# Four gate and branch products per layer, moved from the merge into the last attention pair

### What is the reference?

```python
def hybrid_mixer(h, w_in, b_forget, sinks, rel_table, w_branch, w_out):
    proj = jnp.einsum('bsd,de->bse', h, w_in)
    qa, ka, va, qb, kb, vb, fb, qc, kc, vc, gates = jnp.split(proj, split_points, axis=-1)
    o_a = sliding_window_sink_attention(...)
    o_b = forgetting_attention(...)
    o_c = chunked_relpos_attention(heads(qc, C_HEADS), heads(kc, C_HEADS), heads(vc, C_HEADS), rel_table)
    branches = jnp.stack([o_a, o_b, o_c], axis=2)                          # (b,s,3,W)
    y = jnp.einsum('bskw,kwd->bskd', branches, w_branch)                  # (b,s,3,D)
    g = jax.nn.sigmoid(gates.reshape(b, s, N_BRANCH, D_MODEL))
    merged = jnp.sum(g * y, axis=2)
    return jnp.einsum('bsd,de->bse', merged, w_out)

def chunked_relpos_attention(q, k, v, rel_table):
    ...
        sc = jnp.einsum('bqhd,bshd->bhqs', qc, kc).astype(jnp.float32) * scale + bias
        sc = jnp.where(valid[None, None, None, :], sc, NEG_INF)
        p = jax.nn.softmax(sc, axis=-1)
        return jnp.einsum('bhqs,bshd->bqhd', p.astype(vc.dtype), vc)
```

### Which lines change?

For the merge's first block (dc = 0), token groups 0 and 1 and branches A and B (k = 0, 1), the Gate items are cut into six pieces of two matmuls each and put between the steps of C's last pair of each layer, 24 pieces over 18 steps; they use banks 6 and 7. ScalarE takes the sigmoid at the fourth piece, VectorE multiplies at the sixth. The merge leaves these four items out. The gated sums (ACC) lay in the buffer of the attention's probabilities (PT); they move to the end of the buffer W, where A's values lie, and so the clearing of A's buffers for the second layer waits for the end of the merge.

```diff
+    def early_gates(self, l):
+        self.early_us = [self.unit("wmg", l * 24 + k, 1536, k > 0) for k in range(3)]
+        for g in range(2):
+            for k in range(2):
+                tn = self.tmp()
+                yb = ybn = 0
+                for h in range(6):
+                    if h == 0:
+                        gb, gbn = self.open()
+                    elif h == 4:
+                        yb, ybn = self.open()
+                    self.put(Gate(l, 0, g, k, self.early_us[k], yb, ybn, gb, gbn, tn, g, g + 2, h))
+                    if h == 3:
+                        self.close(gb)
+                    elif h == 5:
+                        self.close(yb)
+                    yield 2
...
     def merge(self, l):
...
-                a0 = self.turn("acc", 2)
-                a1 = self.turn("acc2", 2) + 2
-                for k in range(3):
+                a0 = g % 2
+                a1 = g % 2 + 2
+                for k in range(2 if dc == 0 and g < 2 else 0, 3):
...
-                self.run_steps(self.pair_steps(l, i), self.pair_filler(l, i) if i < 7 else None,
-                               96 + (10 if l == 0 and i < 4 else 0))
+                if i < 7:
+                    self.run_steps(self.pair_steps(l, i), self.pair_filler(l, i), 96 + (10 if l == 0 and i < 4 else 0))
+                else:
+                    self.run_steps(self.pair_steps(l, i), self.early_gates(l), 48)
...
-                self.put(ZeroA(1, ("values", last_sid)))
+                self.put(ZeroA(1, ("merged", 0, 7, 3)))
...
-    ACC = PTF.bitcast(F32).rearrange("p (a t) -> p a t", a=4)
+    ACC = RR[:, 20608:24704].bitcast(F32).rearrange("p (a t) -> p a t", a=4)
...
             elif t is Gate:
-                w.wait_ge("unit", it.u)
-                bank(it.gb, it.gbn)
+                if it.h is None or it.h == 0:
+                    w.wait_ge("unit", it.u)
+                    bank(it.gb, it.gbn)
...
-                for kc in range(8):
+                for kc in range(8) if it.h is None else (2 * it.h, 2 * it.h + 1) if it.h < 4 else ():
                     i = mm(e, PS[it.gb][:, :], wg[:, kc, :], HT[:, kc, sl(it.g)], kc == 0, kc == 7)
...
-                for kc in range(4):
+                for kc in range(4) if it.h is None else (2 * it.h - 8, 2 * it.h - 7) if it.h > 3 else ():
                     i = mm(e, PS[it.yb][:, :], wb[:, kc, :], OT[it.k][:, kc, sl(it.g)], kc == 0, kc == 3)
...
-            elif t is Gate:
+            elif t is Gate and it.h in (None, 3):
                 ti = (it.tn - 1) % 4
                 w.wait_ge("gate", it.l, it.dc, it.g, it.k)
...
-            elif t is Gate:
+            elif t is Gate and it.h in (None, 5):
                 ti = (it.tn - 1) % 4
                 key = (it.l, it.dc, it.g)
```

More of the change, by code:

```diff
@@ L63 @@
 Turn = namedtuple("Turn", "gid stage l p g m bank bn")
-Gate = namedtuple("Gate", "l dc g k u yb ybn gb gbn tn a0 a1")
+Gate = namedtuple("Gate", "l dc g k u yb ybn gb gbn tn a0 a1 h")
 Out = namedtuple("Out", "l sub J g dco u half nk bank bn nxt")
@@ L370, in merge @@
         for dc in range(NCH):
-            us = [self.unit("wmg", l * 24 + dc * 3 + k, 1536, k > 0) for k in range(3)]
+            if dc == 0:
+                us = self.early_us
+            else:
+                us = [self.unit("wmg", l * 24 + dc * 3 + k, 1536, k > 0) for k in range(3)]
             for g in range(NG):
-                a0 = self.turn("acc", 2)
-                a1 = self.turn("acc2", 2) + 2
-                for k in range(3):
+                a0 = g % 2
+                a1 = g % 2 + 2
+                for k in range(2 if dc == 0 and g < 2 else 0, 3):
                     r = self.turn("mgb", 4)
@@ L378, in merge @@
                     ybn = self.bank(r)
-                    self.put(Gate(l, dc, g, k, us[k], r, ybn, 4 + r, gbn, self.tmp(), a0, a1))
+                    self.put(Gate(l, dc, g, k, us[k], r, ybn, 4 + r, gbn, self.tmp(), a0, a1, None))
         for g in range(1, NG):
@@ L461, in whole @@
             for i in range(8):
-                self.run_steps(self.pair_steps(l, i), self.pair_filler(l, i) if i < 7 else None,
-                               96 + (10 if l == 0 and i < 4 else 0))
+                if i < 7:
+                    self.run_steps(self.pair_steps(l, i), self.pair_filler(l, i), 96 + (10 if l == 0 and i < 4 else 0))
+                else:
+                    self.run_steps(self.pair_steps(l, i), self.early_gates(l), 48)
             self.flush()
-            last_sid = self.sid - 1
             us = self.merge(l)
             if l == 0:
-                self.put(ZeroA(1, ("values", last_sid)))
+                self.put(ZeroA(1, ("merged", 0, 7, 3)))
             last = self.out_norms(us, l, "o", 0, 8, "f", l)
@@ L833, in tensor @@
             elif t is Gate:
-                w.wait_ge("unit", it.u)
-                bank(it.gb, it.gbn)
+                if it.h is None or it.h == 0:
+                    w.wait_ge("unit", it.u)
+                    bank(it.gb, it.gbn)
                 wg = unit_k(it.u, 1024, 8)
-                for kc in range(8):
+                wb = unit_k(it.u, 512, 4, 1024)
+                for kc in range(8) if it.h is None else (2 * it.h, 2 * it.h + 1) if it.h < 4 else ():
                     i = mm(e, PS[it.gb][:, :], wg[:, kc, :], HT[:, kc, sl(it.g)], kc == 0, kc == 7)
[L839 to L842, removed]
-                for kc in range(4):
+                if it.h is None or it.h == 3:
+                    i.then_inc(*s_gate.up(("gate", it.l, it.dc, it.g, it.k)))
+                if it.h is None or it.h == 4:
+                    bank(it.yb, it.ybn)
+                    w.wait_ge("ot done", it.l, it.k)
+                for kc in range(4) if it.h is None else (2 * it.h - 8, 2 * it.h - 7) if it.h > 3 else ():
                     i = mm(e, PS[it.yb][:, :], wb[:, kc, :], OT[it.k][:, kc, sl(it.g)], kc == 0, kc == 3)
-                i.then_inc(*s_branch.up(("branch", it.l, it.dc, it.g, it.k), ("unit read", it.u)))
+                if it.h is None or it.h == 5:
+                    i.then_inc(*s_branch.up(("branch", it.l, it.dc, it.g, it.k), ("unit read", it.u)))
             elif t is Out:
```

### What did one profiled run look like?

The page is one execution under the profiler, slowest core; times in us unless marked ns, Lnnn a source line. Parts: engine busy times, 40 slices in busy tenths (PEclk is TensorE's granted clock), DMA queues, the critical chain, the costliest instruction groups (busy, mean ns, idle before and its releaser), DMA issues.

```text
span 2593.2 us, 46735 instructions; the slowest of 8 cores (2587.6 to 2593.2 us)
## 1 busy us (share of the span) xinstructions
PE 2463.9 (95%) x17944; PEld 1297.6 (50%) x17944; DVE 1034.5 (40%) x1815; ACT 916.7 (35%) x1198; POOL 297.8 (11%) x356
## 2 busy tenths in 40 slices
PE   3899999999999999999989899998999999999998
PEld 1456666744444444444435566676444444444443
DVE  1664434334445323132265444333444462322326
ACT  2466675542224310101143576645222261011012
POOL 3411010000002100100130100000000120000002
PEclk8999999999999999999999999999999999999999
DMA  9315322212224643333432111121222522222213
GB/s 206 63 17 81 59 38 64 32 19 37 37 43 122 91 72 49 67 68 62 90 115 31 17 19 27 22 64 20 37 37 37 108 71 42 41 41 41 41 25 130
DMA packets 66535, 148.36 MB, mean 57 GB/s; under 512 B 6592, under 2 KB 19456, under 8 KB 64272
## 3 DMA queue, kind: packets, MB, share of 16 engines
q0 software_dynamic: 55712, 99.76, 24.9%
q1 hardware_dynamic: 10608, 45.61, 5.2%
HBM read 228.12 MB, written 16.97 MB: 95 GB/s over the span
## 4 chain that ended last, share of the span: by engine, by line
PE 86%; DVE 5%; DMA 3%; issue 3%; ACT 1%; POOL 1%; DVEq 0%; POOLq 0%; ACTq 0%
PE ps L680 74%; PE ps L679 12%; DMA sb_WS<-win 1%; DMA sb_WS<-wada 1%; DVE sb_W L1023 1%; DVE sb_W L1021 1%; DVE sb_RCP L1080 1%; DVE sb_OTM L1086 1%; ACT sb_PT L930 1%; POOL sb_W L1160 0%; DVE sb_XT L988 0%; DVE sb_TMPF L997 0%; DVE sb_RCP L1076 0%; ACT sb_HT L908 0%; DVE sb_XT L1124 0%
## 5 line engine op out<-in xcount | busy, mean ns | idle before, releaser
L680 PE MATMUL ps<-sb_HT,sb_WS 128*128 128x512 bf16 (+1 forms) x5760 | 1334.5, 381 | 41.6 <-DMA sb_WS<-win 11.5
L680 PEld LDWEIGHTS ps<-sb_HT,sb_WS 128*128 128x128 bf16 (+1 forms) x5760 | 551.3, 98 | 694.8 <-issue 74.6
L930 ACT ACTIVATE sb_PT<-ps 128x1024 bf16<-128x1024 f32 x454 | 463.9, 1024 | 338.8 <-PE ps L679 331.2
L680 PE MATMUL ps<-sb_W,sb_WS 128*128 128x512 bf16 x1920 | 418.0, 379 | 0.6 <-DVE sb_W L1131 0.6
L955 ACT ACTIVATE sb_TMPF<-ps 128x512 f32<-128x512 f32 x176 | 104.7, 597 | 696.0 <-PE ps L680 696.0
L1131 DVE TENSOR_TENSOR sb_W<-ps,sb_TMPF 128x512 bf16<-128x512 f32 x176 | 121.4, 691 | 484.5 <-PE ps L680 471.8
L680 PEld LDWEIGHTS ps<-sb_W,sb_WS 128*128 128x128 bf16 x1920 | 187.5, 98 | 226.7 <-issue 1.6
L679 PE MATMUL ps<-sb_W 128*128 128x512 bf16 (+3 forms) x1212 | 295.1, 333 | 0.0
L1124 DVE SCALAR_TENSOR_TENSOR sb_XT<-ps,sb_modT,sb_XT 128x512 f32<-128x512 f32 x256 | 186.4, 748 | 154.2 <-PE ps L680 153.6
L949 ACT ACTIVATE sb_TMPF<-ps 128x512 f32<-128x512 f32 x192 | 114.6, 597 | 376.1 <-PE ps L680 372.7
L679 PEld LDWEIGHTS ps<-sb_W,sb_PT 128*128 128x128 bf16 x3792 | 174.4, 97 | 94.0 <-issue 37.0
(11 more groups left out here) (76 smaller groups left out, 1308.3 us busy)
## 6 DMA issues: line engine op xcount, KB each, us to landing
sb_WS<-wada POOLq DMA_DIRECT2D x48, 512.0 KB, 9.3
sb_WS<-wfi POOLq DMA_DIRECT2D x44, 512.0 KB, 6.4
sb_WS<-wmg POOLq DMA_DIRECT2D x48, 384.0 KB, 5.4
sb_XT<-x SPq DMA_DIRECT2D x8, 2048.0 KB, 18.1
sb_WS<-win POOLq DMA_DIRECT2D x60, 256.0 KB, 4.7
sb_WS<-wfo POOLq DMA_DIRECT2D x24, 512.0 KB, 6.1
xs<-sb_XT SPq DMA_DIRECT2D x4, 2048.0 KB, 7.2
sb_XT<-xs SPq DMA_DIRECT2D x4, 2048.0 KB, 17.5
```

The source lines that it names most:

```text
L680: return e.matmul(o, lhsT=l_, rhs=r_, start=st, stop=sp)
L930: i = e.activation(out=PTF[:, pp * 1024:(pp + 1) * 1024], in_=PSA[:, base * GS:(base + 2) * GS], func=AF.Exp)
```

### How fast was the old version?

| | before |
|---|---|
| time, median of 3 runs | 2593.3 us (2593.09 to 2593.51) |
| profiled execution, its time | 2594.98 us |
| its span on the slowest core | 2593.2 us |
| TensorE busy | 2463.9 us (95%) |
| VectorE busy | 1034.5 us (40%) |
| ScalarE busy | 916.7 us (35%) |
| GpSimd busy | 297.8 us (11%) |
| exponentials of 128x1024 (line 930) | 454 of 1.024 us |

### What was predicted before the run?

ScalarE was taken to bound C's last pair, TensorE the merge. Per layer the pair grows 10.5 to 12 us and the merge shrinks 10.4, some 2 us lost in all: 2595 us, 8 in 10 between 2585 and 2609.

### What happened to the run time?

Run time went up by 0.53%.

| | before | after |
|---|---|---|
| time, median of 5 runs | 2593.4 us | 2608.5 us |
| ratio, 95% interval | | 1.0053 (1.0041 to 1.0065) |
| span of the profiled execution, slowest core | 2593.2 us | 2606.7 us |
| ScalarE busy | 916.7 us | 937.7 us |
| TensorE busy | 2463.9 us | 2469.5 us |

The kernel became slower by 0.5%. The medians also hold runs that were disturbed; the ratios leave those out.

A forecast was written before the change was run, and what follows sets the result against it.

The forecast's parts named there:

- no change: Whole kernel: time within 0.2% of the kernel before, chance 0.40.
- slower: Whole kernel: time longer than the kernel before by more than 0.2%, chance 0.36.
- the sum: Per layer: C's last pair grows 10.5 to 12 us, the merge shrinks 10.4; some 2 us lost in all.
- ScalarE sets the pace of the pair: C's last pair: of 24.0 us ScalarE is busy 19.38 and 19.60 in the two layers, mostly with exponentials.
- exponentials need a load back after a sigmoid: C's last pair: each early sigmoid costs a load, 0.60 us and a load back, 3.16 us; 12.7 us for four.
- The merge becomes 10.4 us shorter per layer: Merge, bound by TensorE: four products of gate and branch leave it, 2.59 us each, 10.4 us per layer.
- Of the 4.6 us that ScalarE was idle some 2 to 3 us remain: C's last pair: TensorE gets one step ahead during loads, so ScalarE's 4.6 us idle shrinks to 2 to 3 us.
- 10.5 to 12: C's last pair, per layer: growth in us, from 24.0 us to 34.5 to 36 us.
- The strongest way to the other side: C's last pair: no load back, or loads fall into waits; it grows only some 5 us per layer, kernel 2582 us.
- The later clearing of A's buffers costs nothing: After the merge: the later clearing on GpSimd should hide under the output projection.

### Why was the prediction right in its range and wrong in its likeliest case?

The main cause of the slowdown is the reloading of ScalarE's function table: each early sigmoid stands between exponentials and brings two loads of 1.283 us, 16 in the kernel. With the early sigmoids replaced by exponentials the kernel took 2585.7 us instead of 2608.5; with the loads alone put into the kernel before, it took 2620.7 us instead of 2593.5. Part of what the loads cost comes by way of TensorE, which waits for ScalarE meanwhile and then runs at its lower clock for some us.

The prediction said 2595 us, between 2585 and 2609, with "no change" the likeliest (0.40) and "slower" at 0.36. The measured 2608.5 us lies half a microsecond inside the upper end, on the slower side. That it lies inside is the width of the range, and luck: the sum allowed for some 2 us of loss, and there were 15. "The pair" is C's last pair of heads, the stretch of attention into which the early gates were put, from its first exponential to ScalarE's last copy in it. By the steps of the prediction:

- ScalarE sets the pace of the pair, and exponentials need a load back after a sigmoid: right. It added 12.7 us of ScalarE work per layer; the trace shows 32.13 - 19.38 = 12.75 us. The Trainium skill says so too ("ScalarE: Activation LUTs", section "Table sets: the hidden batching unit"): sigmoid and exponential stand in different sets, and calls should be batched by set. This trace agrees: 16 loads for 8 early sigmoids.
- The merge becomes 10.4 us shorter per layer: right at the full clock, too much on the slowest core. Where TensorE's clock was full at the merge's start in both kernels compared (the kernel before, and the changed kernel with matmuls thrown away in TensorE's waits), merge and output projection of layer 0 took 311.21 and 300.86 us, 10.35 us less. On the changed kernel's slowest core they became only 8.9 us shorter, 303.5 us, since the merge began at the lower clock; that core had the lower clock there before as well, but it cost less, 1.2 us against 2.7.
- "Of the 4.6 us that ScalarE was idle some 2 to 3 us remain": this is the step that failed. (The 4.6 us leave out the pair's end; over the whole pair ScalarE was idle for about 6.5 us.) TensorE did get one step ahead during a load, but ScalarE's idle time in the pair rose, by 5.2 us to 11.72 us, instead of falling by about 2. Of this rise some 3.3 us go with TensorE's lower clock, for which the prediction's sum has no term: in the same execution the pair took 40.53 us on a core whose clock stayed full almost to the pair's end, against 43.77 us on the slowest core. The other 1.9 us came at the full clock too (6.50 to 8.43 us on that core). There the rows show six early matmuls, 1.46 us, ahead of a score for which ScalarE waited 1.28 us: TensorE takes its list in order, and the early matmuls had their places fixed in it, also where a score was due. How these 1.9 us divide between the early matmuls and TensorE's waits for the loads is not shown; with the loads alone and no early work ScalarE's idle time rose as well, by 3.7 us at a clock of 0.80.
- So the pair grew by about 17.8 us per layer on the slowest core where 10.5 to 12 was forecast, and the merge shrank by 8.6 to 8.9 us instead of 10.4. The two layers together lost 18.1 us where some 2 was forecast; 2.8 us gained elsewhere, for which no run shows a cause, bring that error down to the 13 us between 2595 and 2608.5.
- The strongest way to the other side, 2582 us if no load back were needed: with no loads among the exponentials the kernel took 2585.7 us. The condition did not hold; the gain priced under it, some 11 us, came to 7.8 us.
- The later clearing of A's buffers costs nothing: right, the output projection took 43.56 us before and 43.55 us after.

The lower clock is a part of the loss, not its root. With the early work kept and the loads taken away it stayed at 0.98 or more in the pair; with the loads alone and no early work it fell to 0.80 to 0.87. And where it stayed full in the changed kernel, the pair still grew by 14.6 us, 12.7 of them ScalarE's own work, against the 10.35 us that the merge can give back. Holding the clock up with thrown-away matmuls won nothing, 2607.9 us, for they added about 2.2 us to the pair themselves.

### What carries over to other kernels?

Work moved into the gaps of another stage is priced on the engine that sets that stage's pace, and with it come the function tables: a sigmoid among exponentials cost ScalarE 3.2 us here, of which 0.6 was the sigmoid, and four of them ate more than the 10.4 us of TensorE time that they bought. Idle time of an in-order engine is not free room: what fills it must stand in the list where the engine waits, not ahead of the result the slow engine wants next. Where the cores of one execution do the same work at different clocks, comparing them prices the clock, which an added workload could not do here, as it cost time of its own. With the early gates in the table already loaded, the same move made this kernel 0.3% faster; a gate that is right and built from the exponential was not tried.

### What did the runs show of the hardware?

TensorE's clock fell to its lower level after a wait of only 2.47 us, but not each time. On core 7 in layer 0 the granted clock was 0.60 and 0.55 in the two stretches of 2 us that follow the one in which the wait ended, and a 512-column matmul then took about 0.4 us instead of 0.216 us (12 of them in 2.59 us at the full clock). On core 0 in layer 1, after a wait of the same 2.47 us behind the same instructions, it stayed at 1.00. So in these runs the length of the wait alone does not tell whether the clock falls. Each such fall cost a pair 1.6 to 1.7 us (40.5, 42.2 and 43.8 us with none, one and two of them). With the loads alone the pair's mean clock was 0.80 to 0.87.

A table load here costs 1.283 us and next to nothing besides: from the end of one exponential to the start of the next, with two loads and a sigmoid of 0.60 us between them, the trace shows 3.22 us. The Trainium skill ("ScalarE: Activation LUTs", section "What ACT_TABLE_LOAD costs") gives the same length of the load and adds a drain of about 1.38 us to every switch, 2.66 us in all. No such drain stands in this trace, and by the times a load cost 1.42 us (22.8 us for 16) where it was taken away and 1.70 us (27.2 us for 16) where it was added, with all that waited on it; here the measurement decides.
